# Three feed-forward ends of a decoder kernel, the last tiles and the next stage's first unit taken by token half

## The edit

The last three `down` tiles (19, 20, 21) are taken for token half 0 first; the second half then takes its three tiles one bank at a time, bank 2 whole and then bank 3 (`last_downs`). Tile 18 is cut in two around the last `up`. `hid_hi` and `hid_lo` get a third slot and the last tiles' slots move. This holds for all four feed-forwards. At N_DIFF, N_F2 and N_MIX the norm is made per token half (`norm_halves` on ACT and on DVE): the transposes of half 0 (`turns(i, 0)`) go behind the same `keep_warm` block as before, each chunk of a half is split on its own (`high_half`, `low_half`), and the first unit (`first_beside`) runs its eight chunks for half 0 (high weights, with the high and low activations side by side), then the transposes of half 1, then the eight chunks for half 1, together with the low weights of both halves. The two parts of the first unit then stand in two banks as a high and a cross sum, which are added afterwards.

The diff, cut to its core (TensorE):

```diff
+FIRST_BANKS = {N_DIFF: (0, 1, 4, 7), N_F2: (0, 1, 6, 7), N_MIX: (0, 1, 4, 5)}
...
+def before(i, whole, halves):
+
+    return sum(halves if j in BEHIND_FFN else whole for j in range(i))
+
+
+def chunk_no(i, t, k):
+
+    return before(i, KC, 2 * KC) + KC * t + k + 1
+
+
+def normed_no(i, t, part):
+
+    return before(i, 3, 4) - 1 + 2 * t + part + 1
+
+
+def turned_at(i, t, k):
+
+    bank = ((2, 3, 0, 1) if t else FIRST_BANKS[i])[k % 4]
+    return bank, slice(SEQ * t + k // 4 * P, SEQ * t + k // 4 * P + P)
...
         def d_slot(d):
 
-            return 2 if d % FT == FT - 1 else d % 2
+            return {FT - 2: 2, FT - 1: 0}.get(d % FT, d % 2)
...
+            def turns(i, t):
+
+                for b in range(4):
+                    if b % 2 == 0:
+                        pe.wait_ge(S("normed"), normed_no(i, t, b // 2))
+                    for k in (b, b + 4):
+                        bank, c = turned_at(i, t, k)
+                        mm = pe.transpose(psum[:, bank, c], normed[:, t, k * P:k * P + P], ident[:])
+                    mm.then_inc(S("norm_tr"), 1)
...
+            def first_beside(i, banks, w_hi, w_lo):
+
+                for t in range(TT):
+                    for k in range(KC):
+                        lo_ready(i, t, k)
+                        for b, w in zip(banks, w_hi):
+                            o = psum[:, b, :].rearrange("p (a t) -> p a t", a=2)[:, :, tok(t)]
+                            pe.matmul(o, w(k), act_hl[:, k, :, tok(t)], start=t == 0 and k == 0, stop=False)
+                        if t:
+                            mm = [pe.matmul(psum[:, b, SEQ:], w(k), act_hi[:, k, :], start=False, stop=k == KC - 1)
+                                  for b, w in zip(banks, w_lo)]
+                    if t == 0:
+                        turns(i, 1)
+                return mm
...
+                    if first and i in BEHIND_FFN:
+                        weights = [[lambda k, v=v[e]: v[:, k, :] for v in views] for e in range(2)]
+                        gate, value = first_beside(i, (4, 5), *weights)
+                        gate.then_inc(S("gate_up"), 1)
+                        value.then_inc(S("used_u"), 1)
+                        return
...
                 def down(t, slot, n, first=False, last=False, tiles=range(TT)):
                     g = t + FT * f
-                    d = 2 if isinstance(t, int) and t == FT - 1 else slot
                     banks = [(tk, c) for tk in tiles for c in range(2)]
                     out = lambda tk, c: psum[:, 2 * tk + c, :]
                     w = lambda c: slice(c * BANK, c * BANK + BANK)
+                    d = d_slot(t) if isinstance(t, int) else slot
                     pe.wait_ge(S("hi_d_done"), g + 1)
                     pe.wait_ge(S("hid_hi_done"), g + 1)
-                    if last:
-
-                        tk, = tiles
-                        high, low = hid_hi[0:n, slot, tok(tk)], hid_lo[0:n, slot, tok(tk)]
-                        pe.wait_ge(S("lo_d_done"), g + 1)
-                        pe.matmul(out(tk, 0), high, hi_d[0:n, d, w(0)], start=False, stop=False)
-                        pe.matmul(out(tk, 0), high, lo_d[0:n, d, w(0)], start=False, stop=False)
-                        pe.matmul(out(tk, 1), high, hi_d[0:n, d, w(1)], start=False, stop=False)
-                        pe.wait_ge(S("hid_lo_done"), g + 1)
-                        pe.matmul(out(tk, 0), low, hi_d[0:n, d, w(0)], start=False, stop=True).then_inc(S("bank_done"), 1)
-                        pe.matmul(out(tk, 1), high, lo_d[0:n, d, w(1)], start=False, stop=False)
-                        mm = pe.matmul(out(tk, 1), low, hi_d[0:n, d, w(1)], start=False, stop=True)
-                        mm.then_inc(S("used_d" if tk else "bank_done"), 1)
-                        return
...
                     for tk, c in banks:
-                        pe.matmul(out(tk, c), hid_hi[0:n, slot, tok(tk)], hi_d[0:n, d, w(c)], start=first, stop=False)
+                        pe.matmul(out(tk, c), hid_hi[0:n, d, tok(tk)], hi_d[0:n, d, w(c)], start=first, stop=False)
                     pe.wait_ge(S("lo_d_done"), g + 1)
                     for tk, c in banks:
-                        pe.matmul(out(tk, c), hid_hi[0:n, slot, tok(tk)], lo_d[0:n, d, w(c)], start=False, stop=False)
+                        pe.matmul(out(tk, c), hid_hi[0:n, d, tok(tk)], lo_d[0:n, d, w(c)], start=False, stop=False)
 
                     pe.wait_ge(S("hid_lo_done"), g + 1)
                     for tk, c in banks:
-                        mm = pe.matmul(out(tk, c), hid_lo[0:n, slot, tok(tk)], hi_d[0:n, d, w(c)], start=False, stop=False)
+                        mm = pe.matmul(out(tk, c), hid_lo[0:n, d, tok(tk)], hi_d[0:n, d, w(c)], start=False, stop=last)
+                        if last:
+                            mm.then_inc(S("bank_done"), 1)
                     if TT - 1 in tiles:
                         mm.then_inc(S("used_d"), 1)
+
+                def last_downs(tk):
+
+                    for c in range(2):
+                        w = slice(c * BANK, c * BANK + BANK)
+                        for t in range(FT - 3, FT):
+                            n, d = width(f, t), d_slot(t)
+                            mm = mm3(psum[:, 2 * tk + c, :], hid_hi[0:n, d, tok(tk)], hid_lo[0:n, d, tok(tk)],
+                                     hi_d[0:n, d, w], lo_d[0:n, d, w], False, t == FT - 1)
+                        if c == 0:
+                            mm.then_inc(S("bank_done"), 1)
+                    mm.then_inc(S("used_d"), 3)
...
                 up(20, 0, P)
-                down(18, 0, P)
+                down(18, 0, P, tiles=[0])
                 up(21, 1, width(f, 21))
-                down(19, 1, P)
-
+                down(18, 0, P, tiles=[1])
+
+                down(19, 1, P, tiles=[0])
                 down(20, 0, P, tiles=[0])
                 down(21, 1, width(f, 21), last=True, tiles=[0])
-                down(20, 0, P, tiles=[1])
-                down(21, 1, width(f, 21), last=True, tiles=[1])
+                last_downs(1)
...
-                first_pair(psum[:, bank_of(0), :], U_QK, N_DIFF).then_inc(S("used_u"), 1)
+                first_beside(N_DIFF, (5, 6), *[[lambda k, v=v, h=h: v[:, k, h * P:h * P + P] for h in range(2)]
+                                               for v in (unit_view(hi_u, U_QK), unit_view(lo_u, U_QK))])[1]\
+                    .then_inc(S("used_u"), 1)
...
-                first_pair(psum[:, 4, :], U_NQ, N_MIX).then_inc(S("used_u"), 1)
+                first_beside(N_MIX, (6, 7), *[[lambda k, v=v, h=h: v[:, k, h * P:h * P + P] for h in range(2)]
+                                              for v in (unit_view(hi_u, U_NQ), unit_view(lo_u, U_NQ))])[1]\
+                    .then_inc(S("used_u"), 1)
...
+            for i, stage in ((N_F0, lambda: ffn(0)), (N_DIFF, diff), (N_F1, lambda: ffn(1)), (N_F2, lambda: ffn(2)),
+                             (N_MIX, mix), (N_F3, lambda: ffn(3))):
+                if i in BEHIND_FFN:
+                    keep_warm(WARM[i][0])
+                    turns(i, 0)
+                else:
+                    norm_transposes(i)
+                stage()
```

ScalarE:

```diff
+            def bank_squares(i, n):
+
+                j = POST_OF[i]
+                bank_ready(i, n)
+                if n >= 2:
+                    act.wait_ge(S("post_sums"), 4 * j + n - 1)
+                act.activation(junk[:, n % 2 * BANK:n % 2 * BANK + BANK], psum[:, n, :], ACT.Square, scale=1 / ROOT_D,
+                               accum_out=st[:, ST_OF[f"post{j}"], 4 + n:5 + n]).then_inc(S("post_sums"), 1)
...
+            def high_half(i, t, k):
+
+                act.wait_ge(S("norm_tr"), before(i, 4, 8) + 4 * t + k % 4 + 1)
+                if k >= 4:
+
+                    act.wait_ge(S("act_lo"), chunk_no(i, t, k - 4))
+                bank, c = turned_at(i, t, k)
+                act.activation(act_hi[:, k, t * P:t * P + P], psum[:, bank, c], ACT.Copy,
+                               scale=vecs[:, V_OF_NORM[i] + k:V_OF_NORM[i] + k + 1]).then_inc(S("act_hi"), 1)
+
+            def norm_halves(i):
+
+                if i in POST_OF:
+                    for n in range(2):
+                        bank_squares(i, n)
+                    split_part(SECOND[i], 1)
+                    bank_squares(i, 2)
+                act.wait_ge(S("resid_ready"), 3 * (i - 1) + 1)
+                if i in POST_OF:
+                    act.wait_ge(S("post_sums"), 4 * POST_OF[i] + 3)
+                row_squares(i, 0, 0, D + 1, 0).then_inc(S("row_means"), 1)
+                if i in POST_OF:
+                    act.wait_ge(S("row_means"), i + 2)
+                    bank_squares(i, 3)
+                    act.wait_ge(S("post_sums"), 4 * POST_OF[i] + 4)
+                    for k in range(4):
+                        high_half(i, 0, k)
+                act.wait_ge(S("row_means"), i + 2)
+                for c, (c0, c1) in enumerate(((0, BANK), (BANK, D + 1))):
```

(208 more changed lines are left out.)

81 lines of the change are left out of this document (27 added, 54 removed), and 4 rows, old and new, of the table ROOTS.

## The computation

```python
def rms_norm(x, g):
    xf = x.astype(jnp.float32)
    y = xf * lax.rsqrt(jnp.mean(xf * xf, -1, keepdims=True) + EPS)
    return (y * g.astype(jnp.float32)).astype(x.dtype)
...
def conv_ffn(x, w_up, conv_w, conv_b, w_down):
    u = x @ w_up
    s = u.shape[1]
    half = CONV_W // 2
    up = jnp.pad(u, ((0, 0), (half, half), (0, 0)))
    c = conv_b
    for j in range(CONV_W):
        c = c + conv_w[j] * up[:, j:j + s]
    g, val = c[..., :FFN_HIDDEN], c[..., FFN_HIDDEN:]
    return (jax.nn.gelu(g) * val) @ w_down
...
    h = x
    for i in range(DEPTH):
        kind, j = i % N_MIXERS, i // N_MIXERS
        a = rms_norm(h, norm_g[i, 0])
...
        h = h + rms_norm(a, norm_g[i, 1])
        f = conv_ffn(rms_norm(h, norm_g[i, 2]), ffn_w_up[i], ffn_conv_w[i], ffn_conv_b[i], ffn_w_down[i])
        h = h + rms_norm(f, norm_g[i, 3])
    return h
...
def swiglu(x, w_gu, w_down):
    gate, up = jnp.split(x @ w_gu, 2, axis=-1)
    return (jax.nn.silu(gate) * up) @ w_down
...
    h = x
    for l in range(DEPTH_2):
        h = h + 0.5 * swiglu(rms_norm_2(h, ffn1_norm[l]), ffn1_w_gu[l], ffn1_w_down[l])
        h = h + hybrid_mixer(rms_norm_2(h, mix_norm[l]), w_in[l], cmp_pos_k[l], cmp_pos_v[l],
                             cmp_k_w1[l], cmp_k_w2[l], cmp_v_w1[l], cmp_v_w2[l],
                             lower_bounds[l], hgrn_out_norm[l], w_out[l])
        h = h + 0.5 * swiglu(rms_norm_2(h, ffn2_norm[l]), ffn2_w_gu[l], ffn2_w_down[l])
    return rms_norm_2(h, final_norm)
```

## Where the time went without the edit

| what | before |
|---|---|
| median of 3 runs | 1155.11 us (1155.09 to 1155.31) |
| the profiled execution's own time | 1155.48 us |
| its span | 1153.7 us, granted clock 0.998 |
| TensorE (PE) busy | 1135.6 us, 98% |
| VectorE (DVE) busy | 804.0 us, 70% |
| ScalarE (ACT) busy | 701.8 us, 61% |
| chain that ended last | PE 88%, DVE 6%, ACT 3% |

### One profiled run, no edit

One profiled execution on the slowest core, in us unless ns is written; L12 is line 12 of the kernel. 1 busy time (PEld: TensorE's weight loads), 2 busy tenths in 40 slices (PEclk: granted clock), 3 DMA queues, 4 the chain that ended last, 5 costly groups with the idle time before them and its releaser, 6 DMA issues.

```text
span 1153.7 us, 19079 instructions
## 1 busy us (share of the span) xinstructions
PE 1135.6 (98%) x6607; PEld 981.0 (85%) x6617; DVE 804.0 (70%) x1230; ACT 701.8 (61%) x1233; POOL 51.0 (4%) x73
## 2 busy tenths in 40 slices
PE   9999999999999999999999999999999999999997
PEld 7987888888899878888888888888998878888886
DVE  5856788888756578888887665656657656655655
ACT  6665667766566666766666554546585656555543
POOL 0100000000100010000001000000000320000000
PEclk9999999999999999999999999999999999999999
DMA  7705567667344455666654766654783006776761
GB/s 246 246 8 147 171 198 214 205 179 226 114 144 144 159 154 166 203 199 198 205 170 135 219 198 184 200 164 139 205 265 135 2 13 170 219 213 172 202 160 63
DMA packets 237172, 194.74 MB, mean 169 GB/s; under 512 B 11230, under 2 KB 219712, under 8 KB 237120
## 3 DMA queue, kind: packets, MB, share of 16 engines
q1 hardware_dynamic: 237040, 194.01, 55.9%
q10 hardware_dynamic: 80, 0.03, 0.0%
HBM read 192.97 MB, written 1.05 MB: 168 GB/s over the span
## 4 chain that ended last, share of the span: by engine, by line
PE 88%; DVE 6%; ACT 3%; issue 1%; POOL 1%; DMA 0%; DVEq 0%; POOLq 0%; ACTq 0%
PE psum L853 24%; PE psum L858 13%; PE psum L884 6%; PE psum L887 6%; PE psum L891 6%; PE psum L667 6%; PE psum L669 6%; PE psum L668 6%; PE psum L723 1%; PE psum L1383 1%; DVE lo_u L2026 1%; DVE resid_eps L2104 1%; DVE lo_u L1998 1%; PE psum L841 1%; POOL st L584 1%
## 5 line engine op out<-in xcount | busy, mean ns | idle before, releaser
L853 PE MATMUL psum<-act_hl,hi_u 128*128 128x512 f32 x1312 | 326.7, 391 | 1.1 <-ACT hi_u L1506 1.1
L2026 DVE TENSOR_TENSOR lo_u<-raw_u,hi_u 128x2048 fp32r<-128x2048 f32 x103 | 236.1, 2292 | 93.8 <-ACT hi_u L1488 54.4
L853 PEld LDWEIGHTS psum<-act_hl,hi_u 128*128 128x128 f32 x1312 | 240.5, 188 | 48.0 <-issue 1.9
L858 PEld LDWEIGHTS psum<-act_hl,lo_u 128*128 128x128 f32 x1312 | 178.8, 190 | 13.8 <-DVE lo_u L2026 1.1
L858 PE MATMUL psum<-act_hl,lo_u 128*128 128x256 f32 x1312 | 183.1, 282 | 0.3 <-DVE lo_u L2026 0.2
L1506 ACT ACTIVATE hi_u<-raw_u 128x2048 fp32r<-128x2048 f32 x72 | 137.3, 1907 | 12.2 <-DMA raw_u<-in_ffn_w_gu 12.2
L2165 DVE TENSOR_TENSOR arena<-psum,arena 128x256 f32<-128x256 f32 x174 | 73.1, 422 | 99.4 <-ACT arena L1608 99.1
L1608 ACT ACTIVATE arena<-psum 128x256 f32<-128x256 f32 x174 | 64.7, 377 | 121.9 <-PE psum L858 112.4
L2175 DVE SCALAR_TENSOR_TENSOR arena<-arena,vecs 128x255 f32<-128x255 f32 x176 | 85.0, 483 | 38.5 <-ACT arena L1616 27.4
L2031 DVE TENSOR_TENSOR lo_d<-raw_d,hi_d 128x1024 fp32r<-128x1024 f32 x88 | 106.7, 1216 | 4.1 <-ACT hi_d L1515 4.1
L1998 DVE TENSOR_TENSOR lo_u<-raw_u,hi_u 128x1024 fp32r<-128x1024 f32 (+6 forms) x84 | 78.2, 971 | 28.2 <-ACT hi_u L1485 28.0
(11 more groups left out here) (305 smaller groups left out, 1804.5 us busy)
## 6 DMA issues: line engine op xcount, KB each, us to landing
raw_u<-in_ffn_w_up SPq DMA_DIRECT2D x88, 512.0 KB, 5.6
raw_d<-in_ffn_w_down SPq DMA_DIRECT2D x86, 512.0 KB, 3.4
raw_u<-in_ffn_w_gu SPq DMA_DIRECT2D x84, 512.0 KB, 5.7
raw_u<-in_diff_w_qkv SPq DMA_DIRECT2D x24, 512.0 KB, 4.6
raw_u<-in_w_in SPq DMA_DIRECT2D x24, 512.0 KB, 4.4
raw_u<-in_mla_w_o SPq DMA_DIRECT2D x8, 512.0 KB, 4.4
raw_u<-in_diff_w_o SPq DMA_DIRECT2D x8, 512.0 KB, 4.1
raw_u<-in_w_out SPq DMA_DIRECT2D x8, 512.0 KB, 4.5
```

The costliest lines, as they stand in the source:

```text
L853: pe.matmul(o, hi[:, k, :], act_hl[:, k].rearrange("p a t -> p (a t)"), start=k == 0, stop=False)
L858: mm = pe.matmul(o[:, SEQ:], lo[:, k, :], act_hl[:, k, 0, :], start=False, stop=k == KC - 1)
L2026: dve.tensor_tensor(v[0], v[1], v[2].bitcast(F32), ALU.subtract).then_inc(S("lo_u_done"), 1)
```

## Expected

TensorE was taken to bound the kernel except at the seams, where the chain through VectorE, ScalarE and GpSimd ends last. 2.8 + 1.1 - 0.6 = 3.3 us slower; predicted 1158.2 us, range 1151.5 to 1162.

## On the chip

About level: a run takes 0.48% more time than it did.

The changed kernel takes 1160.62 us (1160.08 to 1161.92) against 1155.21 us of the kernel before: a ratio of 1.0048, with a 95% interval of 1.0036 to 1.0060. It is 5.4 us slower; the forecast time, 1158.2 us, is 3.0 us above the same 1155.21.

The account below looks back on a forecast made before the run.

Parts of the forecast that it names:

- Direction and mechanism: At the seams: half 0's transposes wait behind the zeros, VectorE's order delays half 1's additions to 6.0 us; slower, chance 0.5.
- the 16 products (1.9 us) taken out of the way: N_DIFF's first unit: 16 of 48 products move ahead of half 1's transposes, 1.9 us, leaving 3.8 us behind them.
- The size of the seams: N_DIFF and N_F2 lose about 1.4 us each, 14.0 against 12.6; N_MIX loses 1.1, 11.0 against 9.9.
- The term that was too large: End of the last feed-forward: may give back 0.6 us, since bank 2 is added before bank 3 is done.
- The forecast's own terms: Whole kernel: 2.8 us lost at N_DIFF and N_F2, 1.1 at N_MIX, 0.6 given back; 3.3 us slower.

## Review

### Why the prediction was right, and where its sum fell short

A seam here is the stretch from the last product of a feed-forward to the end of the next stage's first unit; half 0 and half 1 are the two token halves.

**The main cause.** The change costs 5.4 us (1160.62 against 1155.21) mainly because, at three seams (N_DIFF and N_F2, with a norm behind the feed-forward, and N_MIX, without), the transposes of token half 0 are queued behind a block of products of zeros that only keep TensorE busy (16, 16 and 6 of them), and the work of half 1 stands behind half 0's first chunks on VectorE and on ScalarE. Half 1 sets the end of the seam. With the zeros cut to 8, 8 and 0 and nothing else touched the kernel took 1157.56 us against 1154.98 of the kernel before that ran beside it: 2.8 of the 5.4 us were gone. In its trace the three seams are 1.44, 1.23 and 1.27 us shorter than the changed kernel's. The two at full clock, N_F2 and N_MIX, took 12.68 and 9.80 us, where the kernel before the change takes 12.59 and 9.89.

**Direction and mechanism: right.** It was forecast that half 0's transposes would go no earlier than the zeros let them, that VectorE would idle before half 0's first low chunk (the low part of its first chunk of features) with half 1's additions behind it, and that this would outweigh the 16 products (1.9 us) taken out of the way. The trace of the changed kernel shows 1.20 us of idle time there, and the additions begin 4.45 us after the feed-forward instead of 1.86. They end 5.9 us after it, where 6.0 were forecast, and at N_F2 the first product of half 1 begins 9.97 us after it, where 10.2 were forecast. So the outcome is not luck, though the stated range, 1151.5 to 1162 us, would have held a gain too. VectorE did not take the additions although their data were there: at N_DIFF the last value that they need was done at 295.63 by the profile, and half 0's chunk ahead of them began at 296.80. This is what the Trainium skill says of these queues (TensorE: Matmul & The Clock Gate, "Architectural detail: the array is 16× 32×32, not 1× 128×128"): ScalarE and VectorE take their instructions in strict first-in, first-out order. The trace agrees, with those 1.2 us.

**The size of the seams: right.** Forecast were 1.4 us at each of the two seams behind a norm and 1.1 us at the third; measured were 1.32 us (N_F2), 1.18 us (N_MIX), and at N_DIFF 2.26 us in the profiled execution. The 0.9 us on top at N_DIFF are the clock. With the old order of the last tiles put back, the clock stayed at 2.4 GHz there and the seam was 1.32 us longer than before (13.93 against 12.61). In the changed kernel TensorE was granted 1.2 GHz from about 300.4 to 303.8 us, after a stretch in which it was busy for 1.49 of 2.70 us. With 8 zeros ahead and 4 more put into that idle stretch the clock stayed at 2.4 GHz, and the same seam took 12.68 us; with 8 ahead and none inside it fell to 1.2 GHz and the seam took 13.43. It does not seem to fall in every execution: the kernel with 8 zeros ahead and none inside took 1156.57 us in one, at a mean granted clock of 0.999, and 1157.75 us in another, at 0.997.

**The term that was missing.** The forecast had no cost at the ends of the feed-forwards. Each of the stretches that end with the second, third and fourth feed-forward is 0.41 to 0.44 us longer; as the trace shows the second end's wait at the first end too, four ends make about 1.7 us. It is the larger part of the gap between the forecast 3.0 and the measured 5.4 us. With the old order of the last tiles put back, these stretches were as long as before the change (175.30 us for the one up to the third end). The traces show two causes for it. At the first two ends the low part of tile 21's weights now stands behind other work of VectorE and is done 0.3 us after TensorE wants it; the three groups of that tile's products start 0.44 us late in all. At the third and fourth ends TensorE does not wait for it. There tile 21 has 64 rows instead of 128, and the new order goes from one height to the other five times instead of three, at about 0.2 us each (two product starts 0.32 to 0.34 us apart instead of 0.23). No run tried either piece by itself. Both can be seen in the diff, the split one tile later and the narrow tile taken once per bank; the forecast set neither against TensorE's time.

**The term that was too large.** 0.6 us were forecast to come back at the end, since bank 2 is added before bank 3 is done. Measured: 0.21 us (4.16 to 3.95 us from the end of the last feed-forward to VectorE's last instruction).

**The sum again.** 1.3 + 1.32 + 1.18 at the seams without the clock, 1.7 at the ends, minus 0.2: 5.3 us, of the measured 5.4. The forecast's own terms (1.4 twice, 1.1, minus 0.6) make 3.3 us, a little more than the 3.0 of the time that it names. The parts tried one at a time agree: the new last tiles alone cost 0.84 us (1155.82 against 1154.98, with 0.2 us per seam given back because the banks are done earlier), the new norm and first unit alone 4.67 us (1159.65 against 1154.98).

**What the explanation had too narrow.** VectorE's order was named as what ties half 1 to the zeros. With the first low chunk put behind the additions on VectorE, and nothing else, the additions came 1.3 us earlier, but the seam N_F2 shortened only from 13.91 to 13.45 us, and the kernel took 1159.33 us. In that trace ScalarE has the same tie: it takes four of half 0's high chunks before half 1's squares, and these came only 0.5 us earlier.

**Where the saved products went.** Even with fewer zeros the seams did not become shorter than before. There, at N_F2, the first product of half 1 begins 8.74 us after the feed-forward (615.54 against 606.80), where before the change the whole unit begins 6.76 us after it: a delay of 2.0 us, which eats the 1.9 us of products that were moved ahead. Of these 2.0 us, 1.4 are there when half 1's additions begin (3.21 us after the feed-forward instead of 1.84). In the trace they begin 0.2 us after a root that needs half 1's sum of squares, and VectorE takes that sum behind half 0's scaling, 2.27 us after the feed-forward instead of 0.96. The other 0.6 us come between the additions and the product. The halves are not free on the other engines: the eight chunks of one half take ScalarE 2.17 us, so both halves take 4.3, where eight whole chunks took 3.05. No run changed the place of that sum or the size of the pieces, so what either is worth is not shown.

### What to carry to other kernels

Before work is moved into a gap, look at what already fills the gap: zero products that cost nothing while TensorE waited for everything became the first thing on the path when something was ready earlier. On engines that take their work in order, every step of the early half that waits is a wait of the late half if it stands in front of it, on each engine separately. And when the order of the last pieces is changed, check the arrival of each operand against the new time at which it is wanted, and whether pieces of another shape now alternate with the others; the 0.4 us here came back at every feed-forward, at two ends by the one and at two by the other.

### What the runs showed of the hardware

TensorE's granted clock fell at only one of two equal seams, and by the mean clocks not in every execution. At N_DIFF and at N_F2 the changed kernel leaves the same pattern of zeros, gaps and products (1.49 us busy in 2.70 us in both), and the clock fell to 0.50 behind the first and stayed at 1.00 behind the second. With the old order of the last tiles put back, N_DIFF had the same 1.49 us in 2.70 us and the clock stayed at 1.00. So what decides it is not shown. Four zero products in the gap (1.04 us of TensorE's time) kept it at 1.00 in the trace taken with them.

At the narrow last tile of two feed-forwards, the first two products behind a change between stationary tiles of 128 and 64 rows started 0.32 to 0.34 us after the one before them instead of 0.23.
